# Own block of a gated linear recurrence: decay chain begun inside the query products, key products moved to VectorE, norm weights folded into the outer-product sums

## The chip, the cores and the metric

The kernel runs on one Trainium2 chip, on all 8 of its cores, in one launch. The cores exchange nothing. The time of a run is the device time of the slowest core, in microseconds. TensorE does the matrix products, VectorE, ScalarE and GpSimd the elementwise work, and transfers are issued from the queue of SyncE. Each engine works through its own list of instructions in order and waits on semaphores that other engines raise.

## The reference, cut to what matters

One layer: an RMSNorm, an HGRN2 gated linear recurrence with 8 heads of 128 by 128, and a dense SwiGLU, in f32, over 2048 prompt frames and 64 frames of a running stream. With `logf` the logarithm of the forget gate, the recurrence goes chunk by chunk:

```
G = jnp.cumsum(logf, axis=2)
scores = einsum(q * exp(G - g_mid), k * exp(g_mid - G)), lower triangle kept
o = scores @ v + (q * exp(G)) @ state
new_state = exp(g_last) * state + (k * exp(g_last - G)).T @ v
```

The rest is `o` normed, gated with a SiLU and projected out, and then `x + swiglu(rmsnorm(x))`.

## The kernel before, in words

Each core owns 264 of the 2112 frames. To know the recurrence's state at its first frame, it goes over all frames before them in 7 blocks of 256, last frame first. A block makes the forget gates (8 products of 24 matmuls), turns them into decayed keys (VectorE's scan, GpSimd's differences), transposes these, and sums the outer product of raw frames and decayed keys into `m_sum`: 16 sums of 6 matmuls per block (`key_sums`), each added into `m_sum` by VectorE (`add_keys`, L1006). So `m_sum` is a sum over frames of x times key, without the norm's per-feature weight `gmix`. After the last block GpSimd multiplies `m_sum` by `gmix` in 8 instructions (L1418, semaphore `m_ready`).

All products are split: a weight is cut into a high part by ScalarE (`split_hi`) and a low part by VectorE (`split_lo`), and three matmuls stand for one product. Weight pieces of 128 by 1024 come through a ring of four (`w_raw`, then `w_hi` and `w_lo`). A load into a slot waits until the piece four before it was split, and for the value pieces until TensorE has also used the raw piece.

Own block, in TensorE's order: 8 forget products, 8 query products, then 8 value products (`values_and_state`, L408). Each value product is 24 matmuls and 16 more on raw weights that give a part of the incoming state from `m_sum` (L420). Between them stand, after product 4, twelve transposes of the values of heads 0 to 3 (`turn_values`, L482), after product 5 twelve transposes of the keys to the chunk's end (`turn_keys_to_end`, L496), and after product 6 the scores (L458, L462, L468). `turn_values` waits until VectorE has written four value tiles:

```
pe.wait_ge(v_own_ready, 4 * (half + 1))
```

The decay chain of the own block alternates ScalarE and VectorE. ScalarE takes the logarithm of all gates (L808) once the query pieces are split. VectorE makes 8 running sums `gcum` (L1161), the difference to the chunk's middle `grel` (L1166) and to its end (L1170, back into `f_own`). ScalarE makes exponentials of these: `qi`, `qe`, `ke`, `kh` (L812 to L823). VectorE multiplies `qe` and `qi` by the queries (L1175, L1177), GpSimd multiplies `ke` and `kh` by the keys (L1423, L1425). VectorE has, between these steps, the work of each value product: `v_own` (L1128), the state addition `s_in` (L1129) and the low part of one coming weight piece (L956), in that order.

Of the kernel before, what the change touches and what calls it, by code (L numbers as in the profile page):

```python
# [17 lines left out]
ALU = mybir.AluOpType  # L18
ACT = mybir.ActivationFunctionType
# [61 lines left out]
def hybrid_layer(nc, x_pre, x_own, x_tok, w_all, small, state_in, y_t, state_mid, state_end,  # L81
# [128 lines left out]
    m_done, m_added, m_ready = sem("m_done"), sem("m_added"), sem("m_ready")  # L210
# [44 lines left out]
    def by_head(t):  # L255
        return t[:].rearrange("p h t -> p (h t)")
# [41 lines left out]
    with nc.Block() as block:  # L298

        @block.tensor  # L300
        def _(pe):
# [106 lines left out]
            def values_and_state(m):  # L408
# [9 lines left out]
                pe.wait_ge(m_ready, KT)  # L418
# [248 lines left out]
        def _(act):  # L667
# [135 lines left out]
            for m in range(KT):  # L803
                after_piece(m)


            act.wait_ge(own_ready, HEADS)
            act_fn(by_head(f_own), by_head(f_own), ACT.Ln).then_inc(logf_ready, 1)  # L808
            after_piece(KT)

            act.wait_ge(gcum_ready, HEADS)
            act_fn(by_head(qi), by_head(gcum), ACT.Exp).then_inc(e_ready, 1)  # L812
            act_fn(e_last[:, :, 0:2], by_chunk(gcum, 0)[:, :, :, CH - 1], ACT.Exp)
            act_fn(e_last[:, :, 2:4], by_chunk(gcum, 1)[:, :, :, LATE_CH - 1], ACT.Exp).then_inc(e_ready, 1)
            after_piece(KT + 1)

            act.wait_ge(grel_ready, 2)
            act_fn(by_head(qe), by_head(grel), ACT.Exp).then_inc(e_ready, 1)
            act_fn(by_head(ke), by_head(grel), ACT.Exp, scale=-1.0).then_inc(e_ready, 1)
            after_piece(KT + 2)  # L820

            act.wait_ge(glast_ready, 2)
            act_fn(by_head(kh), by_head(f_own), ACT.Exp).then_inc(e_ready, 1)  # L823
            after_piece(KT + 3)
# [125 lines left out]
        def _(dve):  # L950
# [55 lines left out]
            def add_keys(b, q):  # L1006
# [108 lines left out]

            for m in range(KT):
                query(m)
                after_piece(m)

# [39 lines left out]
            dve.wait_ge(logf_ready, 1)  # L1159
            for h in range(HEADS):  # L1160
                nc.vector.tensor_tensor_scan(gcum[:, h], scan_keep[:], f_own[:, h], 0.0, ALU.mult, ALU.add).then_inc(gcum_ready, 1)  # L1161
            values_and_state(0)
            dve.wait_ge(gcum_ready, HEADS)
            for pair, n in enumerate((CH, LATE_CH)):
                middle = by_chunk(gcum, pair)[:, :, :, n // 2:n // 2 + 1].broadcast_to([P, HEADS, 2, n])
                nc.vector.tensor_tensor(by_chunk(grel, pair), by_chunk(gcum, pair), middle, ALU.subtract).then_inc(grel_ready, 1)  # L1166
# [421 lines left out]
```

## Time and profile before

| what | value |
|---|---|
| runs | 723.61 to 723.95 us, median of 3: 723.77 us |
| profiled execution, slowest core (core 1) | span 723.2 us; the page gives no time outside the span |
| spans of the 8 cores | 718.7 to 723.2 us |
| TensorE matmul busy | 693.0 us, 96% of the span |
| VectorE, ScalarE, GpSimd busy | 477.1, 320.8, 240.3 us |
| TensorE's wait before `turn_values`, core 1 | 8.0 us |
| the same wait on the other cores | 7.6 to 8.4 us |
| mean granted TensorE clock, by core | 0.988 to 0.993 |

The granted clock is a share of TensorE's full speed: 1.00 is 2.4 GHz, 0.50 is 1.2 GHz. A wait is the idle time of an engine before an instruction, with the instruction that ended it behind an arrow. The chain that ended last is TensorE for 87% of the span.

### The profile page before, as it was taken

Reading aid. Unit: us, or ns where it says so; the run is one execution under the profiler, and the core shown is the slowest. Engines: PE = TensorE matmul, PEld = TensorE weight load, DVE = VectorE, ACT = ScalarE, POOL = GpSimd, SP = SyncE. Lnnn points to the kernel's source line nnn. Section 1 sums busy time; section 2 is a strip of 40 time slices with the busy share of each in tenths; the row PEclk is TensorE's granted clock in tenths of the full one; section 3 lists DMA queues with packets and bytes.
Section 4 is the critical chain, followed back from the end, with each engine's and each line's share of the span. In section 5 each row is a group of like instructions: output and inputs, shape, how many; then the busy total and the mean of one; then the engine's idle time right before and its main releaser. Section 6 shows DMA issues by size and latency. Waiting matters only on the chain.

```text
span 723.2 us, 12873 instructions; the slowest of 8 cores (718.7 to 723.2 us)
## 1 busy us (share of the span) xinstructions
PE 693.0 (96%) x5118; PEld 657.4 (91%) x5118; DVE 477.1 (66%) x759; ACT 320.8 (44%) x541; POOL 240.3 (33%) x360
## 2 busy tenths in 40 slices
PE   3789999999999999999999959999999999999998
PEld 3778989979889899898899959999999999999998
DVE  4787685785766857758695794726776566665442
ACT  5624434243263342433533642248567444444331
POOL 1666443643534436344591050000032222222000
PEclk9999999999999999999999988999999999999999
DMA  8724101102011111020007122532845655555661
GB/s 236 244 75 103 45 29 59 59 1 88 30 59 30 30 59 59 12 79 1 0 1 263 59 88 59 175 118 80 271 141 189 197 176 184 191 172 163 189 187 55
DMA packets 21083, 76.97 MB, mean 106 GB/s; under 512 B 2608, under 2 KB 3632, under 8 KB 19952
## 3 DMA queue, kind: packets, MB, share of 16 engines
q1 hardware_dynamic: 20304, 74.03, 32.5%
q0 software_dynamic: 576, 2.10, 1.2%
q8 instruction: 41, 0.67, 0.4%
q14 instruction: 18, 0.15, 0.1%
q10 hardware_dynamic: 144, 0.02, 0.0%
HBM read 73.75 MB, written 3.18 MB: 106 GB/s over the span
## 4 chain that ended last, share of the span: by engine, by line
PE 87%; DVE 4%; issue 3%; ACT 2%; DMA 2%; POOL 1%; SPq 0%; DVEq 0%; ACTq 0%; POOLq 0%
PE bank L303 26%; PE bank L305 25%; PE bank L304 25%; PE bank L435 4%; PE bank L354 1%; DMA x_raw<-x_pre 1%; PE bank L420 1%; DVE qe L1175 1%; DVE fn L987 1%; PE bank L537 1%; PE bank L577 1%; PE bank L560 1%; PE bank L324 1%; DVE h_lo L1288 1%; PE bank L482 1%
## 5 line engine op out<-in xcount | busy, mean ns | idle before, releaser
L956 DVE TENSOR_TENSOR w_lo<-w_raw,w_hi 128x1024 fp32r<-128x1024 f32 (+1 forms) x100 | 124.4, 1248 | 77.6 <-ACT w_hi L683 77.3
L683 ACT ACTIVATE w_hi<-w_raw 128x1024 fp32r<-128x1024 f32 (+1 forms) x100 | 103.8, 1041 | 143.2 <-PE bank L305 98.0
L303 PE MATMUL bank<-x_hi,wf_hi 128*128 128x256 f32 (+1 forms) x512 | 149.5, 292 | 11.7 <-DVE x_lo L967 11.7
L304 PE MATMUL bank<-x_lo,wf_hi 128*128 128x256 f32 (+1 forms) x512 | 145.0, 283 | 0.0
L305 PE MATMUL bank<-x_hi,wf_lo 128*128 128x256 f32 (+1 forms) x512 | 144.8, 283 | 0.0
L303 PEld LDWEIGHTS bank<-x_hi,wf_hi 128*128 128x128 f32 x512 | 97.8, 191 | 12.0 <-issue 11.6
L303 PE MATMUL bank<-h_hi,w_hi 128*128 128x264 f32 x352 | 100.6, 286 | 0.7 <-DVE w_lo L956 0.7
L304 PE MATMUL bank<-h_lo,w_hi 128*128 128x264 f32 x352 | 99.7, 283 | 0.0
L305 PE MATMUL bank<-h_hi,w_lo 128*128 128x264 f32 x352 | 99.7, 283 | 0.0
L304 PEld LDWEIGHTS bank<-x_lo,wf_hi 128*128 128x128 f32 x512 | 97.9, 191 | 0.3
L305 PEld LDWEIGHTS bank<-x_hi,wf_lo 128*128 128x128 f32 x512 | 97.7, 191 | 0.0
L303 PE MATMUL bank<-kt_hi,xk_hi 128*128 128x512 f32 x224 | 91.4, 408 | 2.2 <-issue 1.2
L305 PE MATMUL bank<-kt_hi,xk_lo 128*128 128x512 f32 x224 | 88.3, 394 | 0.0
L304 PE MATMUL bank<-kt_lo,xk_hi 128*128 128x512 f32 x224 | 87.9, 392 | 0.0
L1351 POOL TENSOR_TENSOR ssq<-ssq,xsq 128x256 f32<-128x256 f32 (+1 forms) x64 | 50.5, 788 | 109.1 <-ACT xsq L712 101.0
L1015 DVE TENSOR_TENSOR m_sum<-bank,m_sum 128x512 f32<-128x512 f32 x96 | 65.4, 686 | 25.2 <-PE bank L305 25.1
L729 ACT ACTIVATE fn<-fn 128x256 f32<-128x256 f32 (+1 forms) x64 | 26.7, 418 | 109.1 <-DVE fn L981 109.1
L303 PEld LDWEIGHTS bank<-h_hi,w_hi 128*128 128x128 f32 x352 | 66.3, 188 | 1.4 <-DVE w_lo L956 0.9
L304 PEld LDWEIGHTS bank<-h_lo,w_hi 128*128 128x128 f32 x352 | 66.3, 188 | 0.0
L305 PEld LDWEIGHTS bank<-h_hi,w_lo 128*128 128x128 f32 x352 | 66.0, 187 | 0.0
L981 DVE TENSOR_TENSOR fn<-bank,rstd 128x256 f32<-128x256 f32 (+1 forms) x64 | 27.0, 423 | 58.9 <-PE bank L305 50.6
L1437 POOL TENSOR_TENSOR gate_n<-gate_n,rstd 128x264 f32<-128x264 f32 x22 | 31.3, 1421 | 97.5 <-ACT gate_n L925 97.5
(179 smaller groups left out, 1560.9 us busy)
## 6 DMA issues: line engine op xcount, KB each, us to landing
w_raw<-w_all SPq DMA_DIRECT2D x100, 512.0 KB, 4.0
xk_raw<-x_tok SPq DMA_DIRECT2D x14, 512.0 KB, 3.8
x_raw<-x_pre SPq DMA_DIRECT2D x6, 1024.0 KB, 5.0
w_raw<-w_all SPq DMA_DIRECT2D x8, 384.0 KB, 3.2
x_raw<-x_own SPq DMA_DIRECT2D x1, 1056.0 KB, 5.1
x<-x_own SPq DMA_DIRECT2D x1, 1056.0 KB, 7.7
y_t<-y_out SPq DMA_DIRECT2D x8, 132.0 KB, 3.4
x_raw<-x_pre SPq DMA_DIRECT2D x2, 512.0 KB, 9.6
```

The source lines that it names most:

```text
L303: pe.matmul(out, sta_hi, mov_hi, start=start, stop=False, skip_group_check=loose)
L304: pe.matmul(out, sta_hi, mov_lo, start=False, stop=False, skip_group_check=loose)
L305: return pe.matmul(out, sta_lo, mov_hi, start=False, stop=stop, skip_group_check=loose)
L324: pe.matmul(bank[NORM_BANK][:, 0:T], ones[:], ssq[:, 0:T], start=True, stop=True).then_inc(norm_done, 1)
L435: mm = pe.matmul(bank[G_BANK[m % 2]][:, 0:TB], lo if part == 2 else hi, x_lo[:, i] if part == 1 else x_hi[:, i], start=i == 0 and part == ...
L683: act_fn(w_hi[:, n % RING, 0:cols], w_raw[:, i % RING, 0:cols], ACT.Copy).then_inc(w_hi_ready, 1)
L729: act_fn(fn[:, J % 2, 0:T], fn[:, J % 2, 0:T], ACT.Sigmoid).then_inc(sig_ready, 1)
L956: nc.vector.tensor_tensor(lo[:, 0:cols], w_raw[:, i % RING, 0:cols], hi[:, 0:cols].bitcast(F32), ALU.subtract).then_inc(w_lo_ready, 1)
L981: nc.vector.tensor_tensor(fn[:, J % 2, 0:T], bank[f_bank(J)][:, 0:T], rstd[:, 0:T], ALU.mult).then_inc(fn_ready, 1)
L1015: nc.vector.tensor_tensor(to, src, to, ALU.add).then_inc(m_added, 1)
L1351: nc.gpsimd.tensor_tensor(ssq[:, 0:T], ssq[:, 0:T], xsq[:, k % 2, 0:T], ALU.add).then_inc(ssq_ready, 1)
L1437: nc.gpsimd.tensor_tensor(gate_n[:, j % 2], gate_n[:, j % 2], rstd[:], ALU.mult).then_inc(silu_normed, 1)
```

## The change

Three edits. The fold: the product by `gmix` goes into each addition to `m_sum`, a `tensor_scalar` instead of a copy in the first block, a `scalar_tensor_tensor` instead of a `tensor_tensor` in the six after it. GpSimd's 8 scalings and their semaphore go, and TensorE waits for the additions instead. The chain: the logarithm is taken in two halves directly after the own block's last sigmoid, the running sums stand in pairs behind query products 1 to 4, and `grel` behind the last query product. On ScalarE the exponentials move ahead by one weight piece each. The key products `ke` and `kh` move from GpSimd to VectorE, between value products.

```
-                pe.wait_ge(m_ready, KT)
+                pe.wait_ge(m_added, QB * BLOCKS)
...
-            for m in range(KT):
+
+            for half in range(2):
+                heads = slice(4 * half, 4 * half + 4)
+                act.wait_ge(own_ready, 4 * half + 4)
+                act_fn(by_head(f_own[:, heads]), by_head(f_own[:, heads]), ACT.Ln).then_inc(logf_ready, 1)
+            for m in range(KT - 1):
                 after_piece(m)
-
-
-            act.wait_ge(own_ready, HEADS)
-            act_fn(by_head(f_own), by_head(f_own), ACT.Ln).then_inc(logf_ready, 1)
-            after_piece(KT)
...
-                    nc.vector.tensor_copy(to, src).then_inc(m_added, 1)
+                    nc.vector.tensor_scalar(to, src, gmix[:, dt:dt + 1], None, ALU.mult).then_inc(m_added, 1)
...
-                nc.vector.tensor_tensor(to, src, to, ALU.add).then_inc(m_added, 1)
+                nc.vector.scalar_tensor_tensor(out=to, in0=src, scalar=gmix[:, dt:dt + 1], in1=to,
+                                               op0=ALU.mult, op1=ALU.add).then_inc(m_added, 1)
...
+            def gate_sums(h):
+
+                dve.wait_ge(logf_ready, h // 4 + 1)
+                nc.vector.tensor_tensor_scan(gcum[:, h], scan_keep[:], f_own[:, h], 0.0, ALU.mult, ALU.add).then_inc(gcum_ready, 1)
+
             for m in range(KT):
                 query(m)
                 after_piece(m)
+                if 1 <= m <= 4:
+                    gate_sums(2 * m - 2)
+                    gate_sums(2 * m - 1)
+            dve.wait_ge(gcum_ready, HEADS)
+            for pair, n in enumerate((CH, LATE_CH)):
+                middle = by_chunk(gcum, pair)[:, :, :, n // 2:n // 2 + 1].broadcast_to([P, HEADS, 2, n])
+                nc.vector.tensor_tensor(by_chunk(grel, pair), by_chunk(gcum, pair), middle, ALU.subtract).then_inc(grel_ready, 1)
...
+            dve.wait_ge(own_ready, HEADS)
+            dve.wait_ge(e_ready, 4)
+            nc.vector.tensor_tensor(by_head(ke), by_head(ke), by_head(k_own), ALU.mult).then_inc(ke_ready, 1)
             values_and_state(3)
+            dve.wait_ge(e_ready, 5)
+            nc.vector.tensor_tensor(by_head(kh), by_head(kh), by_head(k_own), ALU.mult).then_inc(kh_ready, 1)
+            values_and_state(4)
...
-            pool.wait_ge(m_added, QB * BLOCKS)
-            for dt in range(KT):
-                nc.gpsimd.tensor_scalar(m_sum[:, dt], m_sum[:, dt], gmix[:, dt:dt + 1], None, ALU.mult).then_inc(m_ready, 1)
...
-            nc.gpsimd.tensor_tensor(by_head(ke), by_head(ke), by_head(k_own), ALU.mult).then_inc(ke_ready, 1)
-            pool.wait_ge(e_ready, 5)
-            nc.gpsimd.tensor_tensor(by_head(kh), by_head(kh), by_head(k_own), ALU.mult).then_inc(kh_ready, 1)
```

VectorE's list before, from value product 1 to the state addition of product 3. A name's last number is a buffer's, bank0 to bank2 are the banks of the products in turn (bank1 is product 1, bank2 product 2, bank0 product 3), `w_lo` the low part of a weight piece.

```order
L1128 TENSOR_TENSOR v_own_108<-bank1,rstd_68 128x264 [waits pieces_done]
L1129 TENSOR_TENSOR s_in_93<-bank1,s_in_93 128x128
L956 TENSOR_TENSOR w_lo_107<-w_raw_61,w_hi_106 128x1024 [waits w_hi_ready]
L1170 TENSOR_TENSOR f_own_63<-gcum_86 128x8x128
L1170 TENSOR_TENSOR f_own_63<-gcum_86 128x8x136
L1128 TENSOR_TENSOR v_own_108<-bank2,rstd_68 128x264 [waits pieces_done]
L1129 TENSOR_TENSOR s_in_93<-bank2,s_in_93 128x128
L956 TENSOR_TENSOR w_lo_107<-w_raw_61,w_hi_106 128x1024 [waits w_hi_ready]
L1175 TENSOR_TENSOR qe_89<-qe_89,q_own_88 128x2112 [waits e_ready,fn_ready]
L1128 TENSOR_TENSOR v_own_108<-bank0,rstd_68 128x264 [waits pieces_done]
L1129 TENSOR_TENSOR s_in_93<-bank0,s_in_93 128x128
```

The same place now, one product wide at each end.

```order
L1143 TENSOR_TENSOR v_own_108<-bank1,rstd_68 128x264 [waits pieces_done]
L1144 TENSOR_TENSOR s_in_93<-bank1,s_in_93 128x128
L958 TENSOR_TENSOR w_lo_107<-w_raw_61,w_hi_106 128x1024 [waits w_hi_ready]
L1183 TENSOR_TENSOR qe_89<-qe_89,q_own_88 128x2112 [waits e_ready,fn_ready]
L1143 TENSOR_TENSOR v_own_108<-bank2,rstd_68 128x264 [waits pieces_done]
L1144 TENSOR_TENSOR s_in_93<-bank2,s_in_93 128x128
L958 TENSOR_TENSOR w_lo_107<-w_raw_61,w_hi_106 128x1024 [waits w_hi_ready]
L1188 TENSOR_TENSOR ke_90<-ke_90,k_own_62 128x2112 [waits e_ready,own_ready]
L1143 TENSOR_TENSOR v_own_108<-bank0,rstd_68 128x264 [waits pieces_done]
L1144 TENSOR_TENSOR s_in_93<-bank0,s_in_93 128x128
```

The product of `qe` has moved ahead by one value product, the difference to the chunk's end has left this stretch for the one before it, and the product of `ke` stands where that of `qe` stood.

ScalarE's list before, from the split of the last query-stage piece to the exponential of the chunk's end.

```order
L808 ACT_TABLE_LOAD
L808 ACTIVATE f_own_63<-f_own_63 128x2112 [waits own_ready]
L683 ACTIVATE w_hi_106<-w_raw_61 128x1024 [waits pieces_done,w_loaded0]
L812 ACT_TABLE_LOAD
L812 ACTIVATE qi_91<-gcum_86 128x2112 [waits gcum_ready]
L813 ACTIVATE e_last_85<-gcum_86 128x8x2
L814 ACTIVATE e_last_85<-gcum_86 128x8x2
L683 ACTIVATE w_hi_106<-w_raw_61 128x1024 [waits pieces_done,w_loaded1]
L818 ACTIVATE qe_89<-grel_87 128x2112 [waits grel_ready]
L819 ACTIVATE ke_90<-grel_87 128x2112
L683 ACTIVATE w_hi_106<-w_raw_61 128x1024 [waits pieces_done,w_loaded2]
L823 ACTIVATE kh_92<-f_own_63 128x2112 [waits glast_ready]
```

The same exponentials now; the logarithm's table and two halves stand seven pieces earlier.

```order
L812 ACT_TABLE_LOAD
L812 ACTIVATE qi_91<-gcum_86 128x2112 [waits gcum_ready]
L683 ACTIVATE w_hi_106<-w_raw_61 128x1024 [waits pieces_done,w_loaded3]
L814 ACTIVATE e_last_85<-gcum_86 128x8x2
L815 ACTIVATE e_last_85<-gcum_86 128x8x2
L818 ACTIVATE qe_89<-grel_87 128x2112 [waits grel_ready]
L683 ACTIVATE w_hi_106<-w_raw_61 128x1024 [waits pieces_done,w_loaded0]
L820 ACTIVATE ke_90<-grel_87 128x2112
L683 ACTIVATE w_hi_106<-w_raw_61 128x1024 [waits pieces_done,w_loaded1]
L824 ACTIVATE kh_92<-f_own_63 128x2112 [waits glast_ready]
```

Each exponential now stands ahead of the weight piece that it stood behind, and the last piece of the query stage (slot 3) stands behind the first exponential.

## Rows read from the trace of the kernel before

**Rows 1.** The page's head: span and spread over the cores.

```profile
span 723.2 us, 12873 instructions; the slowest of 8 cores (718.7 to 723.2 us)
```

**Rows 2.** TensorE in order of time, value products 4 to 6: start, us, idle before.

```profile
422.72 1.95 PE L420 MATMUL bank<-w_raw,m_sum 128*128 128x128 f32 x16
432.64 2.82 PE L482 MATMUL bank<-ident,v_own 128*128 128x128 f32 x12 [7.98 <-DVE s_in L1129]
439.75 1.95 PE L420 MATMUL bank<-w_raw,m_sum 128*128 128x128 f32 x16
441.53 1.47 PE L496 MATMUL bank<-ident,kh 128*128 128x128 f32 x12
445.75 1.95 PE L420 MATMUL bank<-w_raw,m_sum 128*128 128x128 f32 x16
```

**Rows 3.** Busy time by stretch: PE, PEld, DVE, ACT, POOL, granted clock, DMA share.

```profile
432.60:435.50 2.90, 2.86 (x14) 2.62 (x15) 2.90 (x2) 1.19 (x3) 0.00 (x0) 0.50 0.00 0
441.70:447.70 6.00, 6.00 (x54) 5.88 (x54) 1.70 (x3) 2.16 (x4) 0.00 (x0) 1.00 0.35 87
```

**Rows 4.** VectorE in order of time, own block.

```profile
401.27 0.43 DVE L1114 TENSOR_TENSOR q_own<-bank,rstd 128x264 f32<-128x264 f32 x1 [0.52 <-PE bank L305]
...
405.70 4.90 DVE L1161 TENSOR_TENSOR_SCAN gcum<-scan_keep,f_own 128x264 f32<-128x264 f32 x8 [2.05 <-ACT f_own L808]
...
412.17 2.42 DVE L1166 TENSOR_TENSOR grel<-gcum 128x1024 f32<-128x1024 f32 x2
...
420.36 4.97 DVE L956 TENSOR_TENSOR w_lo<-w_raw,w_hi 128x1024 fp32r<-128x1024 f32 x1 [0.55 <-ACT w_hi L683]
425.26 6.79 DVE L1175 TENSOR_TENSOR qe<-qe,q_own 128x2112 f32<-128x2112 f32 x1
...
432.51 1.21 DVE L956 TENSOR_TENSOR w_lo<-w_raw,w_hi 128x1024 fp32r<-128x1024 f32 x1
433.64 2.35 DVE L1177 TENSOR_TENSOR qi<-qi,q_own 128x2112 f32<-128x2112 f32 x1
```

**Rows 5.** GpSimd in order of time, the key products.

```profile
419.53 4.72 POOL L1423 TENSOR_TENSOR ke<-ke,k_own 128x2112 f32<-128x2112 f32 x1 [37.46 <-ACT ke L819]
424.22 5.61 POOL L1425 TENSOR_TENSOR kh<-kh,k_own 128x2112 f32<-128x2112 f32 x1
```

**Rows 6.** ScalarE in order of time, query and value products.

```profile
384.90 1.06 ACT L683 ACTIVATE w_hi<-w_raw 128x1024 fp32r<-128x1024 f32 x1 [5.94 <-DMA w_raw<-w_all]
...
398.43 1.06 ACT L683 ACTIVATE w_hi<-w_raw 128x1024 fp32r<-128x1024 f32 x1 [1.84 <-PE bank L305]
...
409.60 1.06 ACT L683 ACTIVATE w_hi<-w_raw 128x1024 fp32r<-128x1024 f32 x1 [3.94 <-DMA w_raw<-w_all]
...
411.97 1.97 ACT L812 ACTIVATE qi<-gcum 128x2112 f32<-128x2112 f32 x1
...
414.61 1.06 ACT L683 ACTIVATE w_hi<-w_raw 128x1024 fp32r<-128x1024 f32 x1 [0.43 <-DMA w_raw<-w_all]
...
419.29 1.05 ACT L683 ACTIVATE w_hi<-w_raw 128x1024 fp32r<-128x1024 f32 x1
```

**Rows 7.** Groups by line: the chunk-state updates and the state additions.

```profile
L1208 DVE SCALAR_TENSOR_TENSOR states<-states,e_last,bank 128x128 f32<-128x128 f32 x24 | 6.5, 344 | 0.0
...
L1129 DVE TENSOR_TENSOR s_in<-bank,s_in 128x128 f32<-128x128 f32 x8 | 2.2, 278 | 0.0
```

**Rows 8.** Who waited for whom, TensorE: us in total, times, longest.

```profile
PE bank L303 <- DVE m_sum L1015: 1.0, 6, 0.2
```

**Rows 9.** Two lines of VectorE: duration in ns, smallest, median, largest.

```profile
L1015 DVE TENSOR_TENSOR m_sum<-bank,m_sum x96: 658/692/693, 98.4 to 354.4; 128x512 f32<-128x512 f32 x96
L967 DVE SCALAR_TENSOR_TENSOR x_lo<-x_raw,consts,x_hi x64: 469/477/1003, 11.0 to 352.3; 128x256 fp32r<-128x256 f32 x56, 128x264 fp32r<-128x264 f32 x8
```

**Rows 10.** VectorE in order of time, two neighbouring additions of the last block.

```profile
344.89 0.69 DVE L1015 TENSOR_TENSOR m_sum<-bank,m_sum 128x512 f32<-128x512 f32 x1 [0.27 <-PE bank L305]
...
346.25 0.69 DVE L1015 TENSOR_TENSOR m_sum<-bank,m_sum 128x512 f32<-128x512 f32 x1 [0.27 <-PE bank L305]
```

More of the change, by code:

```diff
@@ L209, in hybrid_layer @@
     xk_hi_ready, xk_lo_ready = sem("xk_hi_ready"), sem("xk_lo_ready")
-    m_done, m_added, m_ready = sem("m_done"), sem("m_added"), sem("m_ready")
+    m_done, m_added = sem("m_done"), sem("m_added")
     own_ready, logf_ready, gcum_ready, grel_ready, glast_ready = sem("own_ready"), sem("logf_ready"), sem("gcum_ready"), sem("grel_ready"), sem("glast_ready")
@@ L255, in by_head @@
     def by_head(t):
-        return t[:].rearrange("p h t -> p (h t)")
+        return t[:, :].rearrange("p h t -> p (h t)")
     def by_chunk(t, pair):
@@ L802, in _ @@
                     split_hi(P_Q + m)
-            for m in range(KT):
+            for half in range(2):
[3 more added lines that the diff above has]
+            for m in range(KT - 1):
                 after_piece(m)
-            act.wait_ge(own_ready, HEADS)
-            act_fn(by_head(f_own), by_head(f_own), ACT.Ln).then_inc(logf_ready, 1)
-            after_piece(KT)
             act.wait_ge(gcum_ready, HEADS)
             act_fn(by_head(qi), by_head(gcum), ACT.Exp).then_inc(e_ready, 1)
+            after_piece(KT - 1)
             act_fn(e_last[:, :, 0:2], by_chunk(gcum, 0)[:, :, :, CH - 1], ACT.Exp)
             act_fn(e_last[:, :, 2:4], by_chunk(gcum, 1)[:, :, :, LATE_CH - 1], ACT.Exp).then_inc(e_ready, 1)
-            after_piece(KT + 1)
             act.wait_ge(grel_ready, 2)
             act_fn(by_head(qe), by_head(grel), ACT.Exp).then_inc(e_ready, 1)
+            after_piece(KT)
             act_fn(by_head(ke), by_head(grel), ACT.Exp, scale=-1.0).then_inc(e_ready, 1)
-            after_piece(KT + 2)
+            after_piece(KT + 1)
             act.wait_ge(glast_ready, 2)
             act_fn(by_head(kh), by_head(f_own), ACT.Exp).then_inc(e_ready, 1)
+            after_piece(KT + 2)
             after_piece(KT + 3)
@@ L1155, in keep_scores @@
                                           src[0:n, 0:count * n].rearrange("p (h t) -> p h t", t=n)).then_inc(sc_kept, 1)
-            dve.wait_ge(logf_ready, 1)
-            for h in range(HEADS):
-                nc.vector.tensor_tensor_scan(gcum[:, h], scan_keep[:], f_own[:, h], 0.0, ALU.mult, ALU.add).then_inc(gcum_ready, 1)
             values_and_state(0)
[L1163 to L1166, printed above, removed]
-            values_and_state(1)
             for pair, n in enumerate((CH, LATE_CH)):
@@ L1170, in _ @@
                 nc.vector.tensor_tensor(by_chunk(f_own, pair), end, by_chunk(gcum, pair), ALU.subtract).then_inc(glast_ready, 1)
-            values_and_state(2)
+            values_and_state(1)
             dve.wait_ge(fn_ready, KT * (OWN + 2))
@@ L1175, in _ @@
             nc.vector.tensor_tensor(by_head(qe), by_head(qe), by_head(q_own), ALU.mult).then_inc(qe_ready, 1)
+            values_and_state(2)
+            dve.wait_ge(own_ready, HEADS)
+            dve.wait_ge(e_ready, 4)
+            nc.vector.tensor_tensor(by_head(ke), by_head(ke), by_head(k_own), ALU.mult).then_inc(ke_ready, 1)
             values_and_state(3)
+            dve.wait_ge(e_ready, 5)
+            nc.vector.tensor_tensor(by_head(kh), by_head(kh), by_head(k_own), ALU.mult).then_inc(kh_ready, 1)
+            values_and_state(4)
             nc.vector.tensor_tensor(by_head(qi), by_head(qi), by_head(q_own), ALU.mult).then_inc(qi_ready, 1)
-            for m in range(4, KT):
+            for m in range(5, KT):
                 values_and_state(m)
```

2 lines of the change are left out of this document (removed).

## The prediction

> **What bounds the kernel now.** The page comes first: on the slowest core the span is 723.2 us [rows 1], and TensorE is busy nearly all of it. A change that only makes VectorE, ScalarE or GpSimd do less is worth nothing here. It must take a wait away from TensorE. So I read next who TensorE waits for. Behind the start of the program one long wait is left, 7.98 us ahead of the twelve value transposes, ended by VectorE's fourth state addition [rows 2]. The reader is to see two things in those rows: the idle time, and that the same twelve transposes and the value product behind them go slowly after it. From 432.64 to the raw-weight part of product 5 at 439.75 it is 7.11 us. The same work (twelve transposes and 24 matmuls) takes from 441.53 to 445.75, 4.22 us. The granted clock says why: 0.50 (1.2 GHz) from 432.6 to 435.5, against 1.00 (2.4 GHz) from 441.7 on [rows 3]. TensorE had stood idle just before the fall.
>
> Then VectorE in that stretch, to see why the fourth addition is late. Behind it in time are a low-part split of 4.97 us and the product of qe, 6.79 us. The same two forms take 1.21 and 2.35 us at 432.51 and 433.64 [rows 4]. In between GpSimd had its two key products, 419.53 to 424.25 and 424.22 to 429.83 [rows 5]. The ends fit: 424.25 + 1.21 = 425.46 and the slow split ends at 425.33; 429.83 + 2.35 = 432.18 and qe ends at 432.05. So VectorE stood still as long as GpSimd ran, and TensorE behind it.
>
> The Trainium skill says of this (SBUF — State Buffer, section "SBUF: two separate sides") that VectorE and GpSimd share a pair of ports, that the first to start holds it for its whole instruction, and that a VectorE operation with two SBUF inputs takes part. By that rule both slow rows are blocked time and no slower arithmetic, and the trace agrees to 0.13 us.
>
> **The key products on VectorE, and the earlier chain.** The ends decide: when is value tile 3 (with its state addition) written, and when does TensorE ask for it? TensorE comes free of product 4 where its 7.98 us of idle begin, at 432.64 - 7.98 = 424.66 [rows 2].
>
> The logarithm: it falls into ScalarE's idle 5.94 us before 384.90 [rows 6]. A table load (1.3 us, the time between the end of the copy of 409.60, at 410.66, and the exponential at 411.97) and two halves of about 1.0 us each come to 3.3, the largest cost I can see being that of two full instructions of 1.97, 5.2 in all. Both fit, so nothing.
>
> The running sums: 4.90 us for eight, 0.61 each [rows 4]. A query stage of VectorE with two of them is 0.43 + 1.21 + 1.22 = 2.86 us. TensorE gives a query product every 1.84 + 1.06 = 2.90 us (ScalarE's copy, which waits for it each time, [rows 6]). The sums therefore fit into the four stages, barely. If they make VectorE late by one or two microseconds, the splits that they push are for pieces that TensorE uses two products later, so the cover is about 6 us.
>
> From the last query on: ScalarE copies piece 6 until 398.43 + 1.06 = 399.5, loads its table and makes qi's exponential until 402.8, copies piece 7 until 403.8. VectorE splits it until 405.0, makes grel (2.42) until 407.5, value tile 0 and its state addition (0.43 + 0.28, [rows 4, 7]) until 408.2. All that is over before the next piece lands, at 409.60 [rows 6]. That piece and the two after it come after TensorE has used a slot, 3.9 us for the load, and the change leaves that alone. So I start from their landings:
>
> 409.60 + 1.06 copy + 1.21 split = 411.9; the difference to the chunk's end 2.42, 414.3; tile 1 and its addition 0.71, 415.0. Next piece 414.61 + 1.06 = 415.7, split 416.9; qe 2.35, 419.2; tile 2, 419.9. Next piece: ScalarE copied it at 419.29 with no wait, so it had landed by then; 420.3, split 421.6; ke 2.35, 423.9; tile 3 and its addition, 424.6. The exponentials of qe, ke and kh (1.97 each) lie in ScalarE's idle time between these copies.
>
> So 424.6 against 424.66: the wait goes, with nothing to spare. Consecutive rows of VectorE overlap by some 0.08 us each, which gives about half a microsecond in hand. Without the idle time I expect no fall of the clock. What is late next: kh (split 1.21 and product 2.35 after 424.6, at 428.2) against the key transposes at 424.66 + 6.0 = 430.7, so not that.
>
> The saving is read from rows 2 alone. From product 4's raw-weight part to product 6's it is 445.75 - 422.72 = 23.03 us. One undisturbed pair is 441.53 - 439.75 + 4.22 = 6.00, two are 12.00. Saved: 11.03 us, 7.98 of it the wait and 3.05 the clock. Bounds: at the lower end of the saving, GpSimd's own duration for ke (4.72) holds for VectorE as well, though 2.35 is the row of the same form on the same engine; then tile 3 is 2.4 us late, and if the clock falls too, 3.05 more stay. I take 2.35 and no wait.
>
> **The fold.** 96 additions become weighted ones. A state update (weight, PSUM and SBUF input, 128 wide) is 344 ns, an addition of the same width 278 [rows 7]. So 66 ns each, 0.692 + 0.066 = 0.758 [rows 9]; the 16 first-block copies get the same at most. What of it shows? TensorE waits for m_sum six times, once per block from the second, at the start [rows 8]: 6 x 0.066 = 0.4 us. Elsewhere the sums come every 346.25 - 344.89 = 1.36 us [rows 10], and VectorE has at most an addition and a low part of x there, 0.758 + 0.477 = 1.24 [rows 9]. That leaves 0.12, so nothing. Bounds: a weighted addition is no shorter than a plain one, so no gain; at most it is held as the x split is at worst, by 1.003 - 0.477 = 0.53 us [rows 9], 3.2 us at the six waits alone. I take 0.4, the nearest row by form.
>
> **GpSimd's 8 scalings** end long before value product 0, and TensorE waits for none. The new wait (all additions done) was met before the query products. Queued behind the scalings was only ke, late for another reason. Nothing either way. VectorE's own gates get quicker beside an idle GpSimd; TensorE runs through there.
>
> **Sum.** -11.03 + 0.4 + 0 = -10.6 us. The profiled span 723.2 becomes 712.6. The median of the runs stands 0.57 us above that span; with it the time is 713.1 us.
>
> **Rivals.**
> A, part of the wait stays. There is no margin in the 424.6. With ke at 4.72 tile 3 comes at 427.0, 2.4 us of wait, and kh at 5.61 would add some 0.8 more at the key transposes; 715.5 to 716.3, and with the clock's fall up to 719.4. For it: every step of the chain is in order behind a landing. Against it: both long rows are explained by GpSimd, which is idle now.
>
> B, the fold paces TensorE (slower than before). The place: sums 6 to 13 of each block, where an addition and an x split share 1.36 us and GpSimd adds squares. x splits read SBUF and are held, some up to 1.003 us. The plain additions never are: largest 693, median 692 [rows 9]. No row shows an addition with a weight beside a busy GpSimd. If each were held by 0.53, VectorE would need 1.77 per sum, 0.41 too much, times 8 sums and 7 blocks = 23 us: 713.1 + 23 = 736. It ends slower than before once the hold is over 0.12 + 10.6 / 56 = 0.31 us. Against it: the median of the x splits themselves is unheld. By the page named above the pair matters for two SBUF inputs: a weight column counted as the second would bring this rival, the tensors alone would not.
>
> C, the stretch is no gain because weights come late afterwards. The loads hang on TensorE's own releases, which all come earlier, and their 3.9 us lie under three more products of over 2.9 us. Then about 723, the wait merely moved.
>
> **How the numbers follow.** Forecast 0.74, A 0.18, B 0.05, C 0.03. The likeliest gives 713.1. Below it there is the 0.4 of the fold and half a microsecond of spread, 712.0; upwards I go into A as far as 718.0, which leaves out part of its clock case, B and C. Faster by over 0.2% (1.4 us, about what a measurement can tell): 0.92, the forecast and A. Within: 0.03, C. Slower: 0.05, B.
>
> **What would show it.** Right: no wait over 1 us before the value transposes, their twelve matmuls in about 1.5 us, granted clock 1.00 from 424 to 447, qe, ke and kh at about 2.35 on VectorE, GpSimd idle from 360 to 450, weighted additions of 0.75 and a wait for m_sum of about 1.4 in total. Wrong in the chain: a wait of 2 us or more with a low-part split or ke ahead of it. Wrong in the fold: additions spread from 0.75 to 1.3, and waits of TensorE for m_sum in the middle of a block.

## The result and the profile after

The changed kernel takes 714.78 us (median of 4 runs, 714.57 to 715.25), against 723.86 us for the kernel before on the same chip (4 runs, 723.61 to 724.2). The ratio is 0.9875, with a 95% interval of 0.9863 to 0.9887: 9.1 us faster. The prediction said 713.1 us, 10.7 faster. The time lies in its range; 1.6 us of the gain are missing, and two of its steps turn out to be mis-sized. Some executions of the kernels below show a lower granted clock on one die and are several per cent longer; the medians and ratios here leave them out.

The page's head of the changed kernel, and its first rows (engine, busy time, share of the span, instructions):

```profile
span 713.5 us, 12866 instructions; the slowest of 8 cores (709.7 to 713.5 us)
...
PE 690.0 (97%) x5118; PEld 654.5 (92%) x5118; DVE 472.2 (66%) x761; ACT 320.7 (45%) x542; POOL 208.4 (29%) x350
```

The span of [rows 1] fell by 9.7, but the slowest core is now core 4, where it was core 1. On the mean of the eight cores the span fell by 9.2 (720.7 to 711.5) and TensorE's busy time by 2.2 (692.1 to 689.9), so about a quarter of the gain is work that runs quicker and the rest is idle time that went.

TensorE in order of time on core 4, value products 4 and 5 (start, us); these answer to [rows 2]:

```profile
424.02 1.95 PE L420 MATMUL bank<-w_raw,m_sum 128*128 128x128 f32 x16
425.81 1.47 PE L482 MATMUL bank<-ident,v_own 128*128 128x128 f32 x12
430.02 1.95 PE L420 MATMUL bank<-w_raw,m_sum 128*128 128x128 f32 x16
```

The reader is to see three things. The twelve transposes of L482 have no bracket: TensorE does not wait. They take 1.47 us and not 2.82. And from product 4 to product 5 it is 430.02 - 424.02 = 6.00 us, the figure that the prediction took for an undisturbed pair. The clock agrees. Busy time by stretch on the same core (PE, PEld, DVE, ACT, POOL, granted clock, DMA share), to set beside [rows 3]:

```profile
424.00:428.00 4.00, 4.00 (x38) 4.00 (x37) 3.31 (x5) 1.06 (x1) 0.00 (x0) 1.00 0.28 93
428.00:447.00 19.00, 19.00 (x203) 18.81 (x202) 12.71 (x18) 6.69 (x11) 0.00 (x0) 1.00 0.20 69
```

VectorE in order of time, from qe to kh; it answers to [rows 4]:

```profile
417.65 2.35 DVE L1183 TENSOR_TENSOR qe<-qe,q_own 128x2112 f32<-128x2112 f32 x1
...
421.28 1.23 DVE L958 TENSOR_TENSOR w_lo<-w_raw,w_hi 128x1024 fp32r<-128x1024 f32 x1 [0.73 <-ACT w_hi L683]
422.42 2.35 DVE L1188 TENSOR_TENSOR ke<-ke,k_own 128x2112 f32<-128x2112 f32 x1
424.69 0.43 DVE L1143 TENSOR_TENSOR v_own<-bank,rstd 128x264 f32<-128x264 f32 x1
425.03 0.28 DVE L1144 TENSOR_TENSOR s_in<-bank,s_in 128x128 f32<-128x128 f32 x1
...
427.14 2.35 DVE L1191 TENSOR_TENSOR kh<-kh,k_own 128x2112 f32<-128x2112 f32 x1
```

No split takes 4.97 any more and no product 6.79. The fourth state addition ends at 425.03 + 0.28 = 425.31. TensorE is through with the raw-weight part of product 4 at 424.02 + 1.95 = 425.97. So the addition is 0.66 us early on this core, the most of the eight; on core 7 it is 0.25.

### The profile page after: what moved, and what is told of

It reads as the page before. It is cut to its first block, busy times and chain, and to the rows that moved or that the text cites. A ratio compares the mean times of both kernels' runs of the same rounds, so it can differ in the third digit from the quotient of the medians.

```text
span 713.5 us, 12866 instructions; the slowest of 8 cores (709.7 to 713.5 us)
## 1 busy us (share of the span) xinstructions
PE 690.0 (97%) x5118; PEld 654.5 (92%) x5118; DVE 472.2 (66%) x761; ACT 320.7 (45%) x542; POOL 208.4 (29%) x350
## 4 chain that ended last, share of the span: by engine, by line
PE 87%; DVE 5%; issue 4%; ACT 2%; DMA 1%; POOL 1%; SPq 0%; DVEq 0%; ACTq 0%; POOLq 0%
PE bank L303 25%; PE bank L305 25%; PE bank L304 25%; PE bank L435 4%; PE bank L420 2%; DVE fn L989 1%; DMA x_raw<-x_pre 1%; PE bank L354 1%; DVE cum L993 1%; PE bank L537 1%; PE bank L577 1%; PE bank L560 1%; DVE m_sum L1017 1%; DVE h_lo L1304 1%; PE bank L324 1%
## 5 line engine op out<-in xcount | busy, mean ns | idle before, releaser
L958 DVE TENSOR_TENSOR w_lo<-w_raw,w_hi 128x1024 fp32r<-128x1024 f32 (+1 forms) x100 | 120.4, 1208 | 81.4 <-ACT w_hi L683 81.2
L303 PE MATMUL bank<-x_hi,wf_hi 128*128 128x256 f32 (+1 forms) x512 | 149.5, 292 | 12.3 <-DVE x_lo L969 12.3
L303 PEld LDWEIGHTS bank<-x_hi,wf_hi 128*128 128x128 f32 x512 | 97.8, 191 | 12.5 <-issue 12.3
L304 PE MATMUL bank<-h_lo,w_hi 128*128 128x264 f32 x352 | 99.7, 283 | 0.0
L305 PE MATMUL bank<-h_hi,w_lo 128*128 128x264 f32 x352 | 99.7, 283 | 0.0
L1017 DVE SCALAR_TENSOR_TENSOR m_sum<-bank,consts,m_sum 128x512 f32<-128x512 f32 x96 | 71.1, 746 | 20.3 <-PE bank L305 18.9
## 6 DMA issues: line engine op xcount, KB each, us to landing
x_raw<-x_pre SPq DMA_DIRECT2D x2, 512.0 KB, 10.2
```

Source lines behind the costliest of these rows:

```text
L303: pe.matmul(out, sta_hi, mov_hi, start=start, stop=False, skip_group_check=loose)
L304: pe.matmul(out, sta_hi, mov_lo, start=False, stop=False, skip_group_check=loose)
L305: return pe.matmul(out, sta_lo, mov_hi, start=False, stop=stop, skip_group_check=loose)
L958: nc.vector.tensor_tensor(lo[:, 0:cols], w_raw[:, i % RING, 0:cols], hi[:, 0:cols].bitcast(F32), ALU.subtract).then_inc(w_lo_ready, 1)
L1017: nc.vector.scalar_tensor_tensor(out=to, in0=src, scalar=gmix[:, dt:dt + 1], in1=to, op0=ALU.mult, op1=ALU.add).then_inc(m_added, 1)
```

## The experiments

In the text below "the own stage" is the time on one core from the last norm matmul ahead of the own block's products (L324) to the first state update (L537). It holds all that this part of the change can give. Before, it was 102.1 to 104.0 us by core, 103.14 in the mean of 8; in the changed kernel it is 92.94 to 92.96 on every core. "A block" is the time from the norm matmul of one block of the recurrence to that of the next.

**1. The fold alone.** The kernel before, with the weighted copies and additions, and without GpSimd's eight scalings.

```diff
-                    nc.vector.tensor_copy(to, src).then_inc(m_added, 1)
+                    nc.vector.tensor_scalar(to, src, gmix[:, dt:dt + 1], None, ALU.mult).then_inc(m_added, 1)
...
-                nc.vector.tensor_tensor(to, src, to, ALU.add).then_inc(m_added, 1)
+                nc.vector.scalar_tensor_tensor(out=to, in0=src, scalar=gmix[:, dt:dt + 1], in1=to,
+                                               op0=ALU.mult, op1=ALU.add).then_inc(m_added, 1)
```

> The kernel before with the fold alone: weighted additions on VectorE, GpSimd's 8 scalings gone, decay chain and key products as before. Theory (the fold only lengthens the six first additions that TensorE waits for, by 0.066 us each): blocks of 47.41 us where they were 47.35, the 8 us wait before the value transposes stays, time about 724.2 us, 0.3 to 0.5 above before. Rival (the scalings' end frees VectorE's gates and with them the stage behind): the wait shrinks by a microsecond or more, time under 722.8.

Measured: 724.67 us against 723.93, ratio 1.001 (1.000 to 1.0019). So the fold alone costs 0.7 us, with an interval from nothing to 1.4. Who TensorE waited for on core 4 (us in total, times, longest):

```profile
PE bank L482 <- DVE s_in L1130: 7.6, 1, 7.6
...
PE bank L303 <- DVE m_sum L1015: 1.4, 6, 0.3
...
PE bank L354 <- DVE kt_lo L998: 0.9, 1, 0.9
```

The long wait stands untouched, so the fold has no share in its going. The m_sum wait is 1.4 in place of the 1.0 of [rows 8]. The third row is one that the prediction did not count; it is taken up below.

**2. The key products alone.** The kernel before, with kh and ke on VectorE behind value tile 3; the gate chain begins where it did, and the additions are plain.

```diff
             values_and_state(3)
+            dve.wait_ge(e_ready, 5)
+            nc.vector.tensor_tensor(by_head(kh), by_head(kh), by_head(k_own), ALU.mult).then_inc(kh_ready, 1)
+            dve.wait_ge(own_ready, HEADS)
+            dve.wait_ge(e_ready, 4)
+            nc.vector.tensor_tensor(by_head(ke), by_head(ke), by_head(k_own), ALU.mult).then_inc(ke_ready, 1)
+            values_and_state(4)
...
-            nc.gpsimd.tensor_tensor(by_head(ke), by_head(ke), by_head(k_own), ALU.mult).then_inc(ke_ready, 1)
...
-            nc.gpsimd.tensor_tensor(by_head(kh), by_head(kh), by_head(k_own), ALU.mult).then_inc(kh_ready, 1)
```

> The kernel before with the key products moved to VectorE behind value tile 3 (kh first, ke behind it), the decay chain as late as before, no fold. Theory (GpSimd's key products hold VectorE, and nothing else makes tile 3 late): by the rows of before the split that took 4.97 us ends at 421.5, qe at 423.8, tile 3 with its state addition at 424.5, TensorE asks at 424.66; the wait before the value transposes is under 0.5 us, the clock stays at 1.00 there, time 714.3 to 714.8. Rival (the earlier chain is needed as well): tile 3 stays late by 2 us or more, the time is 717 to 722.

Measured: 713.50 us, ratio 0.9856 (0.9843 to 0.9869). VectorE in order of time around value tile 3, core 0, and then TensorE:

```profile
420.64 2.35 DVE L1175 TENSOR_TENSOR qe<-qe,q_own 128x2112 f32<-128x2112 f32 x1
...
423.25 0.28 DVE L1129 TENSOR_TENSOR s_in<-bank,s_in 128x128 f32<-128x128 f32 x1
...
425.06 2.35 DVE L1178 TENSOR_TENSOR kh<-kh,k_own 128x2112 f32<-128x2112 f32 x1
427.33 2.35 DVE L1181 TENSOR_TENSOR ke<-ke,k_own 128x2112 f32<-128x2112 f32 x1
```

```profile
423.94 1.47 PE L482 MATMUL bank<-ident,v_own 128*128 128x128 f32 x12
```

The fourth addition ends at 423.53 and TensorE's transposes begin at 423.94, without a wait. The own stage is 92.94, the same as with the early chain. So moving the two products is enough for the whole gain of this stage; with both of them behind value tile 3 the early chain is not needed for it. The change has ke ahead of tile 3. With the late chain its 2.35 us would not fit into the 0.41 that is left here (an estimate from these rows); that order was not run.

**3. The early chain alone.** The changed kernel with ke and kh back on GpSimd behind the same waits as before, and with plain additions.

```diff
-            nc.vector.tensor_tensor(by_head(ke), by_head(ke), by_head(k_own), ALU.mult).then_inc(ke_ready, 1)
...
-            nc.vector.tensor_tensor(by_head(kh), by_head(kh), by_head(k_own), ALU.mult).then_inc(kh_ready, 1)
...
+            nc.gpsimd.tensor_tensor(by_head(ke), by_head(ke), by_head(k_own), ALU.mult).then_inc(ke_ready, 1)
+            pool.wait_ge(e_ready, 5)
+            nc.gpsimd.tensor_tensor(by_head(kh), by_head(kh), by_head(k_own), ALU.mult).then_inc(kh_ready, 1)
```

> The changed kernel with the key products back on GpSimd and without the fold: only the decay chain is early. Theory (contention is the cause, and comes along with the earlier exponentials): GpSimd's ke starts some 6 us earlier and lies across the difference to the chunk's end, kh across qe and the next split; VectorE alternates with it, tile 3 is some 5 us late and the clock falls, time 718 to 722. Rival (the earlier chain is what took the wait away): no wait before the value transposes, time 714.3 to 714.8.

Measured: 719.87 us, ratio 0.9949 (0.9936 to 0.9962). GpSimd on core 4, and then TensorE:

```profile
411.70 4.97 POOL L1432 TENSOR_TENSOR ke<-ke,k_own 128x2112 f32<-128x2112 f32 x1 [30.82 <-ACT ke L820]
```

```profile
427.95 2.82 PE L482 MATMUL bank<-ident,v_own 128*128 128x128 f32 x12 [4.47 <-DVE s_in L1143]
```

TensorE still waits 4.5 us for the fourth addition, the granted clock is 0.50 from 428 to 432, and the own stage is 99.7 in the mean. Of the 10.2 us that the stage can give, the chain alone gives 3.4. GpSimd starts ke at 411.70 here, against 419.53 in [rows 5], and still meets VectorE's work ahead of tile 3: the difference to the chunk's end takes 6.95 us and the split ahead of the tile 5.13.

**4. Chain and key products, without the fold.** The changed kernel with plain additions and GpSimd's scalings (the lines of experiment 1, the other way round).

> The changed kernel without the fold: plain additions, GpSimd scales m_sum as before, chain early and key products on VectorE. Theory (the fold costs 0.4 us and frees nothing that counts): blocks of 47.35 us, no wait before the value transposes, time 714.4, 0.4 below the changed kernel's 714.8. Rival (GpSimd's scalings beside the own gates make the chain late): a wait of a microsecond or more before the value transposes, time 716 or more.

Measured: 713.65 us, ratio 0.9860 (0.9848 to 0.9873); own stage 92.96, blocks 47.35 as before. It is 1.1 us under the changed kernel, which is the fold's price a second time, and within 0.2 us of experiment 2.

**5. GpSimd kept busy.** The changed kernel, with two products of the old form on GpSimd that write to grel when nobody reads it any more. The result of these products is not used.

```diff
+            pool.wait_ge(e_ready, 4)
+            nc.gpsimd.tensor_tensor(by_head(grel), by_head(grel), by_head(k_own), ALU.mult).then_inc(spare, 1)
+            pool.wait_ge(spare, 1)
+            pool.wait_ge(e_ready, 5)
+            nc.gpsimd.tensor_tensor(by_head(grel), by_head(grel), by_head(k_own), ALU.mult).then_inc(spare, 1)
```

> The changed kernel, and GpSimd again makes two products of the size of ke and kh at the old places (released by the exponentials of ke and kh), into a tile that nobody reads any more; VectorE keeps its own key products. Theory (a GpSimd product with two SBUF inputs holds VectorE's SBUF work for as long as it runs): splits and products on VectorE between 414 and 425 stretch by 4 to 5 us each, tile 3 is 4 to 8 us late, the wait before the value transposes is back, time 720 to 725. Rival (the gain came from taking a handover between engines out of the chain): no wait, 714.8.

Measured: 723.44 us against 723.51, ratio 0.9995 (0.9984 to 1.0005). The whole gain is gone, though VectorE's own work is that of the changed kernel. GpSimd in order of time on core 0, then VectorE, then TensorE:

```profile
412.87 5.04 POOL L1435 TENSOR_TENSOR grel<-grel,k_own 128x2112 f32<-128x2112 f32 x1 [53.34 <-ACT ke L821]
421.19 6.31 POOL L1438 TENSOR_TENSOR grel<-grel,k_own 128x2112 f32<-128x2112 f32 x1 [3.29 <-ACT kh L825]
```

```profile
412.10 6.95 DVE L1179 TENSOR_TENSOR f_own<-gcum 128x1024 f32<-128x1024 f32 x2
...
422.92 0.42 DVE L1144 TENSOR_TENSOR v_own<-bank,rstd 128x264 f32<-128x264 f32 x1
423.26 0.27 DVE L1145 TENSOR_TENSOR s_in<-bank,s_in 128x128 f32<-128x128 f32 x1
423.46 5.13 DVE L959 TENSOR_TENSOR w_lo<-w_raw,w_hi 128x1024 fp32r<-128x1024 f32 x1
```

```profile
431.45 2.82 PE L483 MATMUL bank<-ident,v_own 128*128 128x128 f32 x12 [6.36 <-DVE s_in L1145]
```

The ends tell it. GpSimd's first product ends at 417.91, and one subtraction of f_own (1.21, half of 2.42) later it is 419.1; the pair ends at 419.05. GpSimd's second ends at 427.50, and a split of 1.23 later it is 428.73; the split ends at 428.59. So the slow rows are standing still until GpSimd is done. In between, the value tile and its addition take 0.42 and 0.27, their usual time, beside the same busy GpSimd: both read a PSUM bank and one tile in SBUF. The Trainium skill says in SBUF — State Buffer, section "SBUF: two separate sides", that the two engines lock each other out of shared ports when VectorE reads two inputs from SBUF; by that rule exactly these rows should be long and those short, and the trace agrees. TensorE waits 6.4 us on this core, and the own stage is 101.95 in the mean.

**6 and 7. Value tile 3 late by one and by three products.** The changed kernel with one, and with three, extra products of 2.35 us on VectorE ahead of value tile 3, GpSimd idle. Their result is not used.

```diff
             nc.vector.tensor_tensor(by_head(ke), by_head(ke), by_head(k_own), ALU.mult).then_inc(ke_ready, 1)
+            nc.vector.tensor_tensor(by_head(grel), by_head(grel), by_head(k_own), ALU.mult).then_inc(spare, 1)
```

> The changed kernel with one product of 2.35 us more on VectorE, between ke and value tile 3, its result unused. In the changed kernel's trace tile 3 with its addition ends 0.65 us before TensorE asks for it. Theory (only that margin covers VectorE): a wait of 1.7 us before the value transposes; without a fall of the clock 716.5, with one up to 719. Rival (more cover than the schedule shows, as the next pieces' landings set the pace): no wait, 714.8.

> As the run with one product more, with three (7.05 us). Theory: a wait of 6.4 us before the value transposes, the granted clock at 0.50 behind it, 1 to 3 us lost to it on top, by core differently: 722 to 724.5. Rival (the clock's fall of the kernel before had another cause than the idle time): wait 6.4, clock 1.00, 721.2.

Measured: 717.08 us with one (ratio 0.9909, 0.9896 to 0.9922), 2.3 over the changed kernel, and 722.90 with three (0.9993, 0.9984 to 1.0002), 8.1 over it. TensorE in order of time with one product, core 7 and then core 0, and with three, core 5:

```profile
422.29 1.95 PE L421 MATMUL bank<-w_raw,m_sum 128*128 128x128 f32 x16
425.90 1.53 PE L483 MATMUL bank<-ident,v_own 128*128 128x128 f32 x12 [1.66 <-DVE s_in L1145]
430.17 1.95 PE L421 MATMUL bank<-w_raw,m_sum 128*128 128x128 f32 x16
```

```profile
421.60 1.95 PE L421 MATMUL bank<-w_raw,m_sum 128*128 128x128 f32 x16
425.55 2.48 PE L483 MATMUL bank<-ident,v_own 128*128 128x128 f32 x12 [2.01 <-DVE s_in L1145]
431.45 1.95 PE L421 MATMUL bank<-w_raw,m_sum 128*128 128x128 f32 x16
```

```profile
421.90 1.95 PE L421 MATMUL bank<-w_raw,m_sum 128*128 128x128 f32 x16
430.89 2.82 PE L483 MATMUL bank<-ident,v_own 128*128 128x128 f32 x12 [7.04 <-DVE s_in L1145]
437.66 1.95 PE L421 MATMUL bank<-w_raw,m_sum 128*128 128x128 f32 x16
```

On core 7 the wait is 1.66, on the eight cores 1.50 to 2.01: the product of 2.35 less 0.34 to 0.85. In the changed kernel the margin is 0.25 to 0.66 by core, so the margin that its rows showed is real. From product to product it is 7.88 us on core 7, so 1.88 over the undisturbed 6.00: nearly the wait alone, and the granted clock stays at 1.00 there, as on six other cores. On core 0 the wait is 2.01 and the stretch 9.85, 3.85 over; the transposes take 2.48, and the granted clock is 0.66 from 425 to 428. It is the one core of the eight on which the clock fell. With three products 15.76 - 6.00 = 9.76, of which 7.04 is the wait and 2.72 the clock. So a tile that is late for another reason, with GpSimd idle, gives the same loss: what decides is when this one addition ends, and the GpSimd products were only the cause of its being late.

**8. The first addition of each block earlier.** Experiment 4 with the first outer-product addition of the second block and later ones ahead of the last gate's scan, to take away the six m_sum waits.

```diff
+                    add_keys(b, 0)
                     decay(b, KT - 1)
                 for q in range(QB):
-                    add_keys(b, q)
+                    if b == 0 or q > 0:
+                        add_keys(b, q)
```

> The changed kernel without the fold (713.65 us by itself), and in blocks 1 to 6 the first addition into m_sum stands ahead of the last forget gate's scan on VectorE. TensorE waits at each block's fourth sum for that addition; from the end of the third sum's matmuls to the fourth's first it is 0.35 us longer than between others. Theory: that gap closes, 6 x 0.35 = 2.1 us, blocks of 47.0 us, time 711.5. Rival (the scan of the last gate, now 0.6 us later, makes the last keys late and TensorE waits for their transpose instead): blocks unchanged or longer, 713.6 or more.

Measured: 710.76 us, ratio 0.9820 (0.9805 to 0.9834), 2.9 under experiment 4, and 2.5 when each is set against the kernel before of its own call. The m_sum waits are gone and the later blocks take 46.90 in place of 47.35. By rows that is 0.45 in each of five blocks and 0.47 in the second, 2.7 in all, which agrees. The profiled execution took 712.05 us, the longest of the four, and one of its cores shows why. ScalarE in order of time on core 4, then VectorE, then TensorE:

```profile
386.43 1.06 ACT L683 ACTIVATE w_hi<-w_raw 128x1024 fp32r<-128x1024 f32 x1 [4.46 <-DMA w_raw<-w_all]
```

```profile
387.52 1.23 DVE L958 TENSOR_TENSOR w_lo<-w_raw,w_hi 128x1024 fp32r<-128x1024 f32 x1 [3.95 <-ACT w_hi L683]
388.66 1.30 DVE L1123 TENSOR_TENSOR_SCAN gcum<-scan_keep,f_own 128x264 f32<-128x264 f32 x2
389.88 0.41 DVE L1118 TENSOR_TENSOR q_own<-bank,rstd 128x264 f32<-128x264 f32 x1
```

```profile
390.43 0.36 PE L303 MATMUL bank<-x_hi,w_hi 128*128 128x264 f32 x1 [1.67 <-DVE q_own L1118]
```

A weight landed late. Behind its split two running sums stand in VectorE's queue ahead of the query tile that TensorE waits for, and the own stage of this core is 94.86. Without the two sums the tile would start some 1.2 us earlier, and some 0.45 of the wait would be left (an estimate from these rows). So the early chain can cost something where a weight lands late. Among the 64 core profiles of kernels with the early chain it is the only such wait; whether it costs them anything in the mean was not settled.

**9 and 10. The same edit in two other kernels.** In 9 it is put into the changed kernel as it is, in 10 into experiment 2 (late chain, plain additions).

> The changed kernel with its fold, and the first addition of blocks 1 to 6 ahead of the last gate's scan. Theory (the fold costs where TensorE waits on VectorE's list: 0.06 us at each block's first addition, some 0.3 us once in the first block, where three weighted copies stand ahead of a low part of keys): with the first addition early the blocks are 46.9 us with the fold as without it, and only the first block's 0.3 to 0.4 us stays; stretch from the first to the second norm matmul 46.4 us on the mean of the cores against 46.0. Rival (weighted additions are slow for TensorE in the middle of a block too): blocks of 47.0 us or more.

> The kernel before with the key products on VectorE behind value tile 3, the chain as late as before, no fold (713.5 us by itself), and the first addition of blocks 1 to 6 early. Theory (the running sums in the query stage are what made one core wait 1.7 us for a query sum when its weight landed late, and they save nothing): no wait for query sums on any core, none before the value transposes, blocks 46.9 us, time 710.8, no slower than the early chain's 711.7. Rival (that wait came from the late landing alone): a core with a landing as late waits as long here, time up to 712.

Measured: 711.35 us (ratio 0.9834, 0.9820 to 0.9848) with the fold, 710.81 us (0.9827, 0.9813 to 0.9840) without. The later blocks take 46.90 in both. So with the first addition earlier, the weighted additions cost these blocks nothing: the fold's price there was paid at the m_sum waits alone. The first block of experiment 9 took 46.09 in the mean where 46.4 was expected; it is taken up below.

Experiment 10 came out at its 710.8, but its comparison with 711.7 does not hold: experiment 8, with the early chain, has a median of 710.76, so the times show no price of that chain. No core of experiment 10 waited for a query sum, and one waited 0.11 us before the value transposes. No run shows how long a core with the late chain waits when a weight lands as late, so its rival stays open.

**11. The low part of the keys ahead of the fourth copy.** Experiment 10, and in the first block one key low part goes ahead of the fourth plain copy.

```diff
                 for q in range(QB):
+                    if b == 0 and q == 3:
+                        keys_low(b, late(b)[q])
...
-                    if q in late(b):
+                    if q in late(b) and (b > 0 or q != 3):
```

> The run with the late chain and the early first addition, and in the first block the low part of keys 5 ahead of the fourth copy into m_sum on VectorE. Theory: TensorE's wait of 0.5 to 0.6 us for that low part, at the transposes behind it, closes by the copy's 0.6 us; time 710.3, 0.5 below the run without it. Rival (TensorE then waits for the copy): no difference, 710.8.

Measured: 710.61 us, ratio 0.9823 (0.9809 to 0.9837). TensorE's wait for the low part is gone on all eight cores, and the first block takes 45.77 in the mean against 46.24. The time hardly shows it: 0.2 under experiment 10, where their runs lie 1.0 to 1.6 apart. This is inconclusive. Experiments 8, 10 and 11 are the best of the study and no different from each other, some 4 us under the changed kernel and 13 under the kernel before.

## Why the prediction was right, and where its steps were mis-sized

**What bounds the kernel, and why VectorE was late.** Right, and shown: experiment 5 brings the loss back by GpSimd alone, experiments 6 and 7 by a late tile alone.

**The chain.** Right for the pieces that decide, measured from the landing of each weight. ScalarE's copies of the three pieces that decide, core 4 of the changed kernel (compare [rows 6]):

```profile
411.13 1.06 ACT L683 ACTIVATE w_hi<-w_raw 128x1024 fp32r<-128x1024 f32 x1 [0.51 <-DMA w_raw<-w_all]
...
415.42 1.06 ACT L683 ACTIVATE w_hi<-w_raw 128x1024 fp32r<-128x1024 f32 x1 [1.37 <-DMA w_raw<-w_all]
...
420.19 1.06 ACT L683 ACTIVATE w_hi<-w_raw 128x1024 fp32r<-128x1024 f32 x1 [1.85 <-DMA w_raw<-w_all]
```

The prediction gave 5.4 us from the first copy's start to the end of tile 1's addition, 5.3 for the next and 5.3 for the last. The last is 425.31 - 420.19 = 5.12. The half a microsecond in hand that it drew from the overlap of neighbouring rows came out as 0.25 to 0.66 by core. The bound with ke at 4.72 did not come true: 2.35, as the row of the same form on the same engine had it. Rival A is out, and C as well: each of the three copies waits for its load, but no product of TensorE waits for a copy. The step on the running sums was too narrow. Its cover of "about 6 us" counts the splits that the sums push, and not the query tile, which stands behind the sums too and for which TensorE can wait directly. In the changed kernel no core waited for it; in experiment 8 one did, for 1.67 us.

**The saving, the first mis-sized term.** "Saved: 11.03 us" was read on core 1, the slowest of that profile. On core 1 it came true (own stage 103.97, then 92.94). But over the eight cores the stage gives 9.2 to 11.1, 10.2 in the mean, and the slowest core of one profile need not be the slowest of the next. The execution that was read was also a long one: of the 47 executions of the kernel before that the experiments were compared with, two have a slowest core above its 723.2 us, and their median is 721.9. The waits hardly differ by core (7.6 to 8.4 us); the clock's part does. TensorE of the kernel before on core 6, in order of time, to set beside core 1 in [rows 2]:

```profile
420.06 1.95 PE L420 MATMUL bank<-w_raw,m_sum 128*128 128x128 f32 x16
429.65 2.82 PE L482 MATMUL bank<-ident,v_own 128*128 128x128 f32 x12 [7.64 <-DVE s_in L1129]
435.24 1.95 PE L420 MATMUL bank<-w_raw,m_sum 128*128 128x128 f32 x16
```

15.18 - 6.00 = 9.18, of which 7.64 is the wait and 1.54 the clock, against 3.05 on core 1. The stretches show when the clock came back (columns as above), core 6 first, then core 1:

```profile
432.60:435.50 2.90, 2.90 (x27) 2.90 (x26) 2.06 (x4) 0.50 (x1) 0.00 (x0) 1.00 0.00 0
```

```profile
435.50:438.00 2.50, 2.50 (x13) 2.50 (x13) 2.16 (x4) 0.59 (x1) 0.00 (x0) 0.50 0.00 0
```

Core 6 has 2.4 GHz again at the latest 2.95 us after its transposes began (at 429.65). Core 1 is still at 1.2 GHz in a stretch that begins 2.86 us after its own (at 432.64) and lasts to 438. The times bear the mean out: experiments 2 and 4, without the fold, are 10.4 and 10.3 us under the kernel before of their call. So this term was 0.8 too large.

**The fold, the second mis-sized term.** The instruction came out as said: the weighted additions of the changed kernel (ns, smallest, median, largest) against 692 in [rows 9].

```profile
L1017 DVE SCALAR_TENSOR_TENSOR m_sum<-bank,consts,m_sum x96: 719/751/752, 99.4 to 355.7; 128x512 f32<-128x512 f32 x96
```

That is 59 ns more, where 66 were forecast. The m_sum wait is 1.4 us, as forecast, and each later block grew by 0.06, six times, 0.36 in all. The step that failed is the one that begins "Elsewhere the sums come every" and ends "That leaves 0.12, so nothing": it looked at the later sums of the last block, and not at the first block. There TensorE waits for the low part of the keys, which stands in VectorE's queue behind weighted copies. VectorE of experiment 1 in order of time, and then TensorE:

```profile
53.01 0.90 DVE L987 TENSOR_SCALAR fn<-fn,oml,lb 128x256 f32<-128x256 f32 x1
...
54.62 0.73 DVE L1012 TENSOR_SCALAR m_sum<-bank,consts 128x512 f32<-128x512 f32 x1
55.26 0.42 DVE L998 TENSOR_TENSOR kt_lo<-bank,kt_hi 128x256 fp32r<-128x256 f32 x1
```

```profile
55.82 0.41 PE L354 MATMUL bank<-ident,k_dec 128*128 128x128 f32 x2 [0.85 <-DVE kt_lo L998]
```

Experiment 2, with plain copies, has this wait at 0.57 on core 0: the copy is 0.66 there, and the gate before it 0.41, not 0.90. But the scan between them takes 1.11 there and 0.75 here, so gate and scan together differ by only 0.14 (52.70 to 54.25 there, 53.01 to 54.70 here); the longer copies are about the other half of the growth. The wait is 0.5 to 0.6 on most cores without the fold, and 0.6 to 0.9 with it. The first block as a whole took 46.37 us with the fold (48 core readings, six kernels) and 46.00 without (48 readings, six kernels), each mean uncertain by 0.07: 0.37 more. The wait's own growth is 0.3 of this; where the rest comes from is not shown. By kernel the means are 46.09 (experiment 9) to 46.49 with the fold and 45.80 to 46.24 without, so a single pair of kernels does not settle it. Rows give the fold 0.7 in all; the times of experiments 1 and 4 say 0.7 and 1.1.

**The sum again.** -10.2 + 0.7 = -9.5, measured -9.1, and the mean of the eight spans fell by 9.2. The remaining 0.3 to 0.4 is less than runs of one kernel differ among themselves, and is left open.

**Rival B** did not come. GpSimd, and then VectorE, in order of time in the last block of the changed kernel:

```profile
346.11 3.67 POOL L1367 TENSOR_TENSOR ssq<-ssq,xsq 128x264 f32<-128x264 f32 x4 [7.72 <-ACT xsq L712]
```

```profile
347.56 0.75 DVE L1017 SCALAR_TENSOR_TENSOR m_sum<-bank,consts,m_sum 128x512 f32<-128x512 f32 x1 [0.21 <-PE bank L305]
348.23 0.93 DVE L969 SCALAR_TENSOR_TENSOR x_lo<-x_raw,consts,x_hi 128x264 fp32r<-128x264 f32 x1
```

The addition lies wholly beside GpSimd's squares and takes 0.75; the x split right behind it, with two SBUF tiles, takes 0.93. No addition of the 96 is over 752 ns. A weight column in SBUF did not make the addition one that is held.

**GpSimd's scalings and the new wait**: nothing, as said. GpSimd has no work from 360.4 us to past 450 on this core.

## What to carry to other kernels

When VectorE rows of one form differ by several microseconds, lay GpSimd's rows beside them and compare the ends: if each long row ends one normal duration after a GpSimd row, the work belongs on one engine, even on the busier one. Read a saving on all cores and take their mean, since the slowest core of a profile carries the largest part of what differs by chance. When an instruction grows by a few hundredths, look at every place where a waited-for result stands behind several of it, at the start of the program too, and see whether the first of a group can go earlier: here that gave 2.7 us by rows for three changed lines.

## What the runs showed of the hardware that was not expected

- After nearly equal waits (7.6 to 8.4 us) the lower clock cost 1.5 to 1.7 us on three cores of the kernel before and 2.7 to 3.1 on the other five. In experiment 6 the clock stayed at 1.00 on the seven cores that waited 1.50 to 1.84 us and fell on the one that waited 2.01, where the stretch was 1.84 us longer than the wait. On core 7, without a fall, it was still 0.22 longer, so some 0.2 of the figures above may not be the clock's.
- Lateness passes both ways: GpSimd's second product took 5.61 us in [rows 5] and 6.31 in experiment 5, against 4.72 for the first one in [rows 5]. In experiment 5 it starts at 421.19 while VectorE is in the product of qe (420.65 to 423.0); 423.0 + 4.72 = 427.72, and it ends at 427.50.
- Waits for the first load differ by core and run: the first matmul began 8.7 to 12.3 us into the span by core in the changed kernel, and the core that began last was the slowest.
